# Perceptrons of a two-layer block: seven products of sums instead of eight in the up projections

## The chip, the cores and the metric

One core of one Trainium2 chip runs the whole program, in 32-bit floating point. The metric is the device time of one execution in microseconds, the median over runs; the profile comes from one further execution of the same program. TensorE multiplies matrices and accumulates in PSUM, VectorE and ScalarE work elementwise on SBUF and PSUM, GpSimd elementwise on SBUF, and SyncE issues most DMAs.

## The reference

The reference is two model blocks one after the other. The change lies in the second, at the end of each of its two layers, in a perceptron with a squared ReLU, after a normalization that scales and shifts by a condition:

```
def squared_relu_mlp(h, w1, w2):
    return jnp.square(jax.nn.relu(h @ w1)) @ w2
...
x = x + g2 * squared_relu_mlp(modulate(rms_norm(x, norm_mlp[i]), sh2, sc2), mlp_w1[i], mlp_w2[i])
if not last:
    ctx = ctx + cg2 * squared_relu_mlp(modulate(rms_norm(ctx, norm_mlp[i]), csh2, csc2), ...)
```

x is 512 tokens of 1024 features, ctx 256 tokens; w1 is 1024 x 4096 and w2 4096 x 1024. In layer 0 both streams go through the perceptron (768 columns), in layer 1 only x (512).

## The kernel before

Features lie on partitions, tokens along the free axis. A product in full precision is made of three (`mm3`, L266 to L270): each operand is split into a high part, rounded to TensorE's faster 32-bit format, and a low part, the rest; high x high, high x low and low x high are accumulated. ScalarE makes every high part (`split_hi`, L208; L776), VectorE every low part (`split_lo`, L223; `rest`, L805).

`mlp_layer` (L2763) runs one layer's perceptron. The 4096 inner features are cut into 16 chunks (CH2) of 256. A chunk has two up tiles of weights (128 x 1024: eight blocks of 128 input features for 128 inner features) and two down tiles. `up(c)` makes 2 x 8 x 3 products for each stream, 512 columns wide for x and 256 for ctx. ScalarE takes the ReLU from PSUM into `mid` (L771), VectorE squares it (L847), ScalarE and VectorE split the square into `a_hi` and `a_lo`. `down(c)` makes eight outputs of 128 features, each from 2 x 3 products per stream; VectorE evicts each output into x (and ctx) with its gate (L863). A new output may start in TensorE only when an earlier one is evicted: two outputs back in layer 0, four in layer 1 (`lag`).

Every engine has its order written out: up(0), then up(c) and down(c - 1) for c = 1 to 15, then down(15). An engine works strictly in its order, so an instruction that waits holds all behind it. Ahead of up(0) `Scales` normalizes: VectorE scales, ScalarE makes h_hi, VectorE h_lo (L565), and counts the low parts in `scales.lo_done`. TensorE's up(0) follows h block by block. In VectorE's down(c) the low part of the second half of the next chunk's square stands behind the second eviction, and the splits of weight tiles behind the fourth and the eighth. The chunks in the middle run in a loop of two, the first three and the last are written out.

`Stream` (L128) brings the weights: four raw slots, four pairs of split slots, SyncE refilling a raw slot when its low part is made. In these two stages GpSimd does nothing but add squares at the very end (`squares.add_all`, L433).

## Time and profile before

| | |
|---|---|
| median of 3 runs | 3829.97 us (3828.12 to 3833.89) |
| profiled execution | 3827.12 us |
| its span | 3825.3 us |
| TensorE busy | 3714.2 us, 97% |
| VectorE busy | 2414.8 us, 63% |
| ScalarE busy | 1390.5 us, 36% |
| GpSimd busy | 180.3 us, 5% |
| layer 0's perceptron, first product to the sums of squares behind it | 2469.55 to 3018.25 us of the span |
| layer 1's perceptron, first product to the store | 3465.22 to 3818.26 us |

The span is what the trace covers; the execution's time is 1.8 us more. Durations of TensorE's products overlap, since the next starts while one drains: what a product costs is read from one start to the next. A row of the order of time gives start, duration, engine (PE TensorE, PEld its weight loads, DVE VectorE, ACT ScalarE, POOL GpSimd), line, operation, out<-in, and in brackets how long the engine had been idle and what ended that. A row by line and shape gives the count, the busy time, the mean in ns, and the idle time ahead. A row of a stretch gives its length, then busy time and count of PE, PEld, DVE, ACT and POOL, the granted clock of TensorE as a share of full speed, the DMA share and GB/s.

### The profile page before, as it was taken

Reading aid. Unit: us, or ns where it says so; the run is one execution under the profiler, and the core shown is the slowest. Engines: PE = TensorE matmul, PEld = TensorE weight load, DVE = VectorE, ACT = ScalarE, POOL = GpSimd, SP = SyncE. Lnnn points to the kernel's source line nnn. Section 1 sums busy time; section 2 is a strip of 40 time slices with the busy share of each in tenths; the row PEclk is TensorE's granted clock in tenths of the full one; section 3 lists DMA queues with packets and bytes.
Section 4 is the critical chain, followed back from the end, with each engine's and each line's share of the span. In section 5 each row is a group of like instructions: output and inputs, shape, how many; then the busy total and the mean of one; then the engine's idle time right before and its main releaser. Section 6 shows DMA issues by size and latency. Waiting matters only on the chain. (4 is left out here: it accounts for less than half of the span.)

```text
span 3825.3 us, 52293 instructions
## 1 busy us (share of the span) xinstructions
PE 3714.2 (97%) x18922; PEld 3094.4 (81%) x18922; DVE 2414.8 (63%) x4342; ACT 1390.5 (36%) x2454; POOL 180.3 (5%) x364
## 2 busy tenths in 40 slices
PE   8999989999999999999999999999999999999999
PEld 6888777888888877888877898888888778687887
DVE  6767674767767667467665378454555574646655
ACT  4223354222422234432234477322222454534222
POOL 0000020000000001200000011100000100000000
PEclk9999999999999999999999999999999999999999
DMA  6443313443444321244431111121121110003332
GB/s 249 136 131 99 107 34 102 141 132 121 146 136 134 109 76 61 78 121 138 127 101 50 50 56 34 56 72 61 60 64 62 51 47 1 28 24 100 97 98 72
DMA packets 96011, 340.87 MB, mean 89 GB/s; under 512 B 10815, under 2 KB 13247, under 8 KB 95068
## 3 DMA queue, kind: packets, MB, share of 16 engines
q1 hardware_dynamic: 73728, 264.96, 22.0%
q0 software_dynamic: 17152, 63.66, 5.2%
q10 hardware_dynamic: 4956, 9.90, 0.7%
q8 instruction: 112, 1.84, 0.2%
q14 instruction: 63, 0.52, 0.0%
HBM read 335.64 MB, written 7.39 MB: 90 GB/s over the span
## 5 line engine op out<-in xcount | busy, mean ns | idle before, releaser
L268 PE MATMUL ps<-h_hi,w_hi 128*128 128x512 f32 (+1 forms) x2770 | 1065.6, 385 | 14.7 <-DVE w_lo L223 8.3
L269 PE MATMUL ps<-h_lo,w_hi 128*128 128x512 f32 (+1 forms) x2770 | 1054.8, 381 | 0.0
L270 PE MATMUL ps<-h_hi,w_lo 128*128 128x512 f32 (+1 forms) x2770 | 1054.1, 381 | 0.0
L268 PEld LDWEIGHTS ps<-h_hi,w_hi 128*128 128x128 f32 x2770 | 522.1, 188 | 122.7 <-DVE w_lo L223 12.9
L270 PEld LDWEIGHTS ps<-h_hi,w_lo 128*128 128x128 f32 x2770 | 521.8, 188 | 100.2
L269 PEld LDWEIGHTS ps<-h_lo,w_hi 128*128 128x128 f32 x2770 | 522.2, 189 | 99.1 <-issue 3.4
L223 DVE TENSOR_TENSOR w_lo<-w_first_raw,w_hi 128x1024 fp32r<-128x1024 f32 x243 | 297.1, 1223 | 310.5 <-ACT w_hi L208 310.4
L208 ACT ACTIVATE w_hi<-w_first_raw 128x1024 fp32r<-128x1024 f32 x241 | 254.8, 1058 | 650.4 <-PE ps L270 644.7
L223 DVE TENSOR_TENSOR w_lo<-w_raw,w_hi 128x1024 fp32r<-128x1024 f32 x185 | 226.3, 1223 | 364.3 <-ACT w_hi L208 364.3
L208 ACT ACTIVATE w_hi<-w_raw 128x1024 fp32r<-128x1024 f32 x185 | 195.8, 1059 | 573.9 <-PE ps L270 570.8
L268 PE MATMUL ps<-a_hi,w_hi 128*128 128x512 f32 x752 | 292.8, 389 | 6.7 <-DVE x L863 6.7
L269 PE MATMUL ps<-a_lo,w_hi 128*128 128x512 f32 x752 | 291.4, 387 | 0.0
L270 PE MATMUL ps<-a_hi,w_lo 128*128 128x512 f32 x752 | 291.3, 387 | 0.0
L268 PE MATMUL ps<-a_hi,w_early_hi 128*128 128x512 f32 x720 | 257.8, 358 | 3.3 <-DVE ctx_x L863 3.3
L269 PE MATMUL ps<-a_lo,w_early_hi 128*128 128x512 f32 x720 | 256.1, 356 | 0.0
L270 PE MATMUL ps<-a_hi,w_early_lo 128*128 128x512 f32 x720 | 255.2, 354 | 0.0
L863 DVE SCALAR_TENSOR_TENSOR x<-ps,x 128x512 f32<-128x512 f32 x352 | 229.3, 684 | 40.4 <-PE ps L270 40.3
L863 DVE SCALAR_TENSOR_TENSOR x<-ps,mod,x 128x512 f32<-128x512 f32 x256 | 188.0, 747 | 91.4 <-PE ps L270 91.4
L1109 ACT ACTIVATE arena<-arena,nm 128x768 f32<-128x768 f32 (+3 forms) x160 | 130.9, 818 | 171.2 <-DVE nm L1137 171.0
L268 PEld LDWEIGHTS ps<-a_hi,w_hi 128*128 128x128 f32 x752 | 141.3, 188 | 41.5 <-DVE x L863 10.2
L758 ACT ACTIVATE a_hi<-val 128x512 fp32r<-128x512 f32 x88 | 55.6, 632 | 323.2 <-DVE val L833 323.2
L270 PEld LDWEIGHTS ps<-a_hi,w_lo 128*128 128x128 f32 x752 | 141.3, 188 | 29.0
(334 smaller groups left out, 5602.5 us busy)
## 6 DMA issues: line engine op xcount, KB each, us to landing
w_first_raw<-in_w_first SPq DMA_DIRECT2D x213, 512.0 KB, 3.5
w_raw<-in_w_first SPq DMA_DIRECT2D x105, 512.0 KB, 3.5
shared<-in_w_ada POOLq DMA_DIRECT2D x96, 512.0 KB, 4.5
w_first_raw<-in_w_mlp SPq DMA_DIRECT2D x64, 512.0 KB, 3.5
w_raw<-in_w_mlp SPq DMA_DIRECT2D x64, 512.0 KB, 3.5
w_first_raw<-in_w_even SPq DMA_DIRECT2D x16, 512.0 KB, 3.5
near_stage<-in_near POOLq DMA_DIRECT2D x32, 256.0 KB, 2.9
w_first_raw<-in_w_odd SPq DMA_DIRECT2D x16, 512.0 KB, 3.6
```

The lines of the kernel that those rows point to most:

```text
L208: act.activation(self.slot(n)[0], self.raw(n), ACT.Copy).then_inc(self.hi_done, 1)
L223: dve.tensor_tensor(lo, self.raw(n), hi.bitcast(F32), ALU.subtract).then_inc(self.lo_done, 1)
L268: pe.matmul(out, lhs[0], rhs[0], start=start, stop=False)
L269: pe.matmul(out, lhs[0], rhs[1], start=False, stop=False)
L270: return pe.matmul(out, lhs[1], rhs[0], start=False, stop=stop)
L758: act.activation(self.hi[0][:, 2 * (c % 2) + j, :], self.val[0][:, j, :], ACT.Copy).then_inc(self.hi_done, 1)
L863: m = dve.scalar_tensor_tensor(out=stream["x"][:, o, :], in0=ps[:, self.down_bank(8 * c + o, s), 0:stream["n"]], scalar=self.gains(s, o), ...
L1109: act.activation(self.row(u, 0, n), self.row(u, 0, n), ACT.Exp, bias=tmp["nm"][:, u % 16:u % 16 + 1], scale=-1.0, accum_out=tmp["sums"][:, ...
```

## The change

A new class `Perceptron` takes the place of `Mlp` and `Stream` in `mlp_layer`. Chunks 0 to 2 are computed as before. For chunks 3 to 15 the tokens are cut into two halves (384 columns in layer 0, across the two streams; 256 in layer 1), the 1024 input features into two halves of four blocks, and the 256 inner features into two. The 2 x 2 blocks of weights and of h then need seven products of sums instead of eight of blocks (Winograd's form of Strassen's scheme): each product is four blocks of input features x three products, 12 of half the columns.

The four sums of h (`combination` 0 to 3) are made once per layer: GpSimd computes them in ten steps over 4 x half columns (`pool`), ScalarE and VectorE split them (`fold_high`, `fold_low`), at fixed places around chunks 1 to 3. GpSimd uses two arrays, a and b; before its sixth step it waits until sum 0 is split, before its ninth until sum 2 is.

The four sums of weights are made for every chunk by VectorE (`add`), two ahead of the evictions in down(c - 2) and two behind the first two evictions; the seven weight operands of 512 columns are split one behind each of the first seven evictions. The results are put together by ScalarE's copies out of PSUM (`keep`) and VectorE's additions (`combine`); VectorE takes ReLU and square in one operation (`square`). Some products accumulate on top of another in its bank (`BANKS`). The raw up tiles have two slots instead of sharing four, and SyncE loads a chunk's pair when all low parts of the chunk before are made; all chunks are written out, without a loop.

```diff
+class Perceptron:
...
+    BANKS = (0, 1, 2, 0, 2, 0, 3)
...
+    def moving(self, i, kk):
+        return [(self.quarter(part, 0, 0), self.quarter(part, 1, 0), self.combination(part, 0),
+                 self.combination(part, 1), self.quarter(part, 1, 1), self.combination(part, 2),
+                 self.combination(part, 3))[i][:, kk, :] for part in range(2)]
+    def source(self, i):
+        return (self.raw[:, 0, 0:512], self.raw[:, 0, 512:1024], self.raw[:, 1, 0:512], self.sums[1],
+                self.sums[2], self.sums[0], self.raw[:, 1, 512:1024])[i]
...
+    def pool(self, pool, scales):
+        q, (a, b) = (lambda part, k, m: self.quarter(part, k, m).bitcast(F32)), self.fold
+        done = [0]
+        def step(out, in0, in1, op):
+            if done[0]:
+                pool.wait_ge(self.folded, done[0])
+            pool.tensor_tensor(out, in0, in1, op).then_inc(self.folded, 1)
+            done[0] += 1
+        pool.wait_ge(scales.lo_done, len(scales.steps))
+        step(a, q(0, 0, 1), q(0, 0, 0), ALU.subtract)
+        step(a, a, q(1, 0, 1), ALU.add)
+        step(a, a, q(1, 0, 0), ALU.subtract)
+        step(b, q(0, 1, 1), a, ALU.subtract)
+        step(b, b, q(1, 1, 1), ALU.add)
+        pool.wait_ge(self.t_lo, 1)
+        step(a, q(0, 1, 1), q(0, 0, 1), ALU.subtract)
+        step(a, a, q(1, 1, 1), ALU.add)
+        step(a, a, q(1, 0, 1), ALU.subtract)
+        pool.wait_ge(self.t_lo, 3)
+        step(a, b, q(0, 1, 0), ALU.subtract)
+        step(a, a, q(1, 1, 0), ALU.subtract)
+    def add(self, dve, c, i):
+        n = 4 * (c - self.plain)
+        a11, a12, a21, a22 = self.source(0), self.source(1), self.source(2), self.source(6)
+        out, in0, in1, op = ((self.sums[0], a11, a21, ALU.subtract), (a21, a21, a22, ALU.add),
+                             (self.sums[1], a21, a11, ALU.subtract),
+                             (self.sums[2], a12, self.sums[1], ALU.subtract))[i]
+        if i == 0:
+            for r in range(2):
+                dve.wait_ge(self.up_in[r], 16 * c)
+            dve.wait_ge(self.up_lo, self.entry(c))
+            if c == self.plain:
+                dve.wait_ge(self.lo_done, 2)
+        else:
+            dve.wait_ge(self.added, n + i)
+        dve.tensor_tensor(out, in0, in1, op).then_inc(self.added, 1)
+    ADDED = {2: 2, 3: 3, 4: 4, 5: 1}
+    def fold_high(self, act, t):
+        act.wait_ge(self.folded, (3, 5, 8, 10)[t])
+        if t == 3:
+            act.wait_ge(self.used, 2 * self.plain)
+        act.activation(self.combination(0, t), self.fold[t == 1], ACT.Copy).then_inc(self.t_hi, 1)
+    def fold_low(self, dve, t):
+        dve.wait_ge(self.t_hi, t + 1)
+        dve.tensor_tensor(self.combination(1, t), self.fold[t == 1], self.combination(0, t).bitcast(F32),
+                          ALU.subtract).then_inc(self.t_lo, 1)
...
+    def up_high(self, act, e, i):
...
+        if i in self.ADDED:
+            act.wait_ge(self.added, 4 * (e - self.plain) + self.ADDED[i])
+        else:
+            act.wait_ge(self.up_in[i // 6], 16 * e)
+        if e > self.plain:
+            act.wait_ge(self.product, 7 * (e - 1 - self.plain) + i + 1)
+        elif i >= 4:
+            act.wait_ge(self.t_lo, 4)
+        else:
+            act.wait_ge(self.used, 2 * self.plain)
+        act.activation(self.Uh[:, self.place(e, i)], self.source(i), ACT.Copy).then_inc(self.up_hi, 1)
+    def up_low(self, dve, e, i):
+        dve.wait_ge(self.up_hi, self.entry(e) + i + 1)
+        src = self.source(i) if self.plain <= e < CH2 else self.raw[:, i, :]
+        dve.tensor_tensor(self.Ul[:, self.place(e, i)], src, self.Uh[:, self.place(e, i)].bitcast(F32),
+                          ALU.subtract).then_inc(self.up_lo, 1)
...
+            k = c - self.plain
+            for i, bank in enumerate(self.BANKS):
+                pe.wait_ge(self.up_lo, self.entry(c) + i + 1)
+                if i in (3, 4, 5):
+                    pe.wait_ge(self.kept, 4 * k + i - 2)
+                elif k == 0:
+                    pe.wait_ge(self.mid_done, 2 * self.plain)
+                elif i == 0:
+                    pe.wait_ge(self.kept, 4 * k)
+                else:
+                    pe.wait_ge(self.combined, 4 * (k - 1) + (0, 1, 2, 0, 0, 0, 4)[i])
+                for kk in range(4):
+                    w = slice(512 * i + 128 * kk, 512 * i + 128 * kk + 128)
+                    hi, lo = self.moving(i, kk)
+                    out = ps[:, bank, 0:self.half]
+                    first, last = kk == 0 and i not in (3, 4, 5), kk == 3
+                    pe.matmul(out, self.Uh[:, w], hi, start=first, stop=False, skip_group_check=True)
+                    pe.matmul(out, self.Uh[:, w], lo, start=False, stop=False, skip_group_check=True)
+                    m = pe.matmul(out, self.Ul[:, w], hi, start=False, stop=last, skip_group_check=True)
+                m.then_inc(self.product, 1)
...
+            done = 7 * (c - self.plain)
+            def keep(products, j, a, bank):
+                act.wait_ge(self.product, done + products)
+                act.activation(mid[:, j, a:a + half], ps[:, bank, 0:half], ACT.Copy).then_inc(self.kept, 1)
+            act.wait_ge(self.lo_done, 2 * c)
+            keep(1, 0, 0, 0)
+            self.down_high(act, c - 1, 0)
+            keep(3, 1, half, 2)
+            self.down_high(act, c - 1, 1)
+            keep(4, 0, half, 0)
+            keep(6, 1, 0, 0)
+            high(c, 0)
+            high(c, 1)
+        def down(c):
...
+            if c == 0:
+                self.fold_high(act, 2)
+            if c == 1:
+                self.fold_high(act, 3)
+            for i in range(self.parts_of(c + 2)):
+                self.up_high(act, c + 2, i)
...
+            if c == 1:
+                self.fold_high(act, 0)
+                self.fold_high(act, 1)
+            down(c - 1)
...
+            m00, m01, m10, m11 = (mid[:, j, a:a + half] for j in range(2) for a in (0, half))
+            self.down_low(dve, c - 1, 0)
+            combine(1, 2, 0, m00, ps[:, 1, 0:half], m00, ALU.add)
+            self.down_low(dve, c - 1, 1)
+            combine(3, 5, 0, m01, ps[:, 2, 0:half], m01, ALU.add)
+            square(0, 2)
+            combine(4, 6, 0, m11, m10, m11, ALU.add)
+            rest(c, 0)
+            combine(4, 7, 3, m10, m10, ps[:, 3, 0:half], ALU.subtract)
+            square(1, 4)
+        def down(c):
+            if c == 1:
+                self.fold_low(dve, 3)
+            adding = self.plain <= c + 2 < CH2
+            if adding:
+                self.add(dve, c + 2, 0)
+                self.add(dve, c + 2, 1)
+            for o in range(8):
+                dve.wait_ge(self.down_done, 8 * c + o + 1)
+                for s, x in enumerate(self.xs):
+                    m = dve.scalar_tensor_tensor(
+                        out=x["x"][:, o, :], in0=ps[:, self.down_bank(8 * c + o, s), 0:x["n"]],
+                        scalar=self.gains(s, o), in1=x["x"][:, o, :], op0=ALU.mult, op1=ALU.add)
+                m.then_inc(self.x_done, 1)
...
+                if o == 1 and c < CH2 - 1:
+                    rest(c + 1, 1)
+                if adding and o < 2:
+                    self.add(dve, c + 2, o + 2)
+                if c < CH2 - 1 and o < self.parts_of(c + 2):
+                    self.up_low(dve, c + 2, o)
+            if c == 0:
+                self.fold_low(dve, 2)
+        up(0)
+        for c in range(1, CH2):
+            up(c)
+            if c == 1:
+                self.fold_low(dve, 0)
+                self.fold_low(dve, 1)
+            down(c - 1)
...
-        xs = [{"n": T, "x": X}] + ([{"n": CT, "x": CX}] if layer < DEPTH - 1 else [])
-        for stream in xs:
-            stream["h"] = (sb(ctx, "h_hi", [128, KC, stream["n"]], F32R),
-                           sb(ctx, "h_lo", [128, KC, stream["n"]], F32R))
-        after = None if layer == DEPTH - 1 else (lambda r: io["w_odd"][r])
-        st = Stream(ctx, S, io["w_mlp"], 4, 4, 16 * (3 + 2 * layer), after, MLP_TILES, early.of(2 * layer))
...
         last = layer == DEPTH - 1
...
-        mlp = Mlp(ctx, S, st, 0, xs, False, gate(layer, 1), tail=squares,
-                  early=None if last else (lambda eng: early.high(eng, 1), lambda eng, n: early.low(eng, 1, n)))
...
+        mlp = Perceptron(ctx, S, xs, early.of(2 * layer), True, gate(layer, 1), scratch, squares,
+                         None if last else (lambda eng: early.high(eng, 1), lambda eng, n: early.low(eng, 1, n)))
...
-                st.load(sp, layer * MLP_TILES)
+                mlp.load(sp, layer * MLP_TILES, None if last else (lambda r: io["w_odd"][r]))
 
             @block.gpsimd
...
+                mlp.pool(pool, scales)
```

## Rows read from the trace of the kernel before

**Rows 1.** The page, part 1: busy us (share of the span), instructions, by engine.

```profile
PE 3714.2 (97%) x18922; PEld 3094.4 (81%) x18922; DVE 2414.8 (63%) x4342; ACT 1390.5 (36%) x2454; POOL 180.3 (5%) x364
```

**Rows 2.** One chunk, layers 0, 1: us, then busy PE, PEld, DVE, ACT, POOL.

```profile
2806.83:2840.92 34.09, 33.88 (x193) 29.59 (x192) 17.51 (x29) 7.64 (x12) 0.00 (x0) 1.00 0.20 62
...
3653.38:3675.14 21.76, 21.76 (x97) 18.03 (x96) 12.89 (x16) 6.47 (x8) 0.00 (x0) 1.00 0.32 97
```

**Rows 3.** Order of time, TensorE, layer 0: start, us, instruction [idle before, releaser].

```profile
2489.74 0.40 PE L268 MATMUL ps<-h_hi,w_hi 128*128 128x512 f32 x1
...
2503.55 0.28 PE L268 MATMUL ps<-h_hi,w_hi 128*128 128x256 f32 x1
...
2506.42 0.40 PE L268 MATMUL ps<-a_hi,w_early_hi 128*128 128x512 f32 x1
...
2511.04 0.50 PE L268 MATMUL ps<-a_hi,w_early_hi 128*128 128x512 f32 x1 [0.26 <-DVE ctx_x L863]
...
2523.73 0.40 PE L268 MATMUL ps<-h_hi,w_hi 128*128 128x512 f32 x1
```

**Rows 4.** Order of time, TensorE, layer 1: up(1), down(0), up(2) begin.

```profile
3479.30 0.39 PE L268 MATMUL ps<-h_hi,w_hi 128*128 128x512 f32 x1
...
3490.18 0.39 PE L268 MATMUL ps<-a_hi,w_early_hi 128*128 128x512 f32 x1
...
3501.06 0.39 PE L268 MATMUL ps<-h_hi,w_hi 128*128 128x512 f32 x1
```

**Rows 5.** Order of time, TensorE, products of 384 columns elsewhere.

```profile
409.23 0.69 PE L268 MATMUL ps<-w_hi,h_hi 128*128 128x384 f32 x1 [2.12 <-DVE w_lo L223]
...
417.54 0.34 PE L269 MATMUL ps<-w_lo,h_hi 128*128 128x384 f32 x1
...
418.78 0.34 PE L270 MATMUL ps<-w_hi,h_lo 128*128 128x384 f32 x1
```

**Rows 6.** Groups by line and shape, VectorE: count, busy us, mean ns, idle.

```profile
L805 DVE TENSOR_TENSOR a_lo<-val,a_hi 128x512 fp32r<-128x512 f32 x152 | 104.5, 687 | 62.5 <-ACT a_hi L758 33.5 <-ACT a_hi L776 28.9
...
L563 DVE TENSOR_TENSOR ckv_lo<-arena,ckv_hi 128x768 fp32r<-128x768 f32 x2 | 1.9, 960 | 0.0
...
L223 DVE TENSOR_TENSOR w_lo<-w_raw,w_hi 128x1024 fp32r<-128x1024 f32 x185 | 226.3, 1223 | 364.3 <-ACT w_hi L208 364.3
...
L863 DVE SCALAR_TENSOR_TENSOR x<-ps,mod,x 128x512 f32<-128x512 f32 x256 | 188.0, 747 | 91.4 <-PE ps L270 91.4
...
L863 DVE SCALAR_TENSOR_TENSOR ctx_x<-ps,mod,ctx_x 128x256 f32<-128x256 f32 x128 | 60.8, 475 | 0.0
```

**Rows 7.** Order of time, VectorE and GpSimd side by side.

```profile
2451.07 1.23 DVE L263 TENSOR_TENSOR w_early_lo<-w_first_raw,w_early_hi 128x1024 fp32r<-128x1024 f32 x1 [3.94 <-ACT w_early_hi L259]
...
2452.22 2.32 DVE L263 TENSOR_TENSOR w_early_lo<-w_first_raw,w_early_hi 128x1024 fp32r<-128x1024 f32 x1
...
2451.27 2.19 POOL L433 TENSOR_TENSOR arena<-arena 128x512 f32<-128x512 f32 x1
```

**Rows 8.** Order of time, ScalarE, after the end of up(1), layer 0.

```profile
2506.68 1.06 ACT L208 ACTIVATE w_hi<-w_raw 128x1024 fp32r<-128x1024 f32 x1 [4.11 <-PE ps L270]
```

**Rows 9.** Groups by line and shape, GpSimd.

```profile
L2017 POOL TENSOR_TENSOR scratch<-bias_bc,topk 128x512 f32<-128x512 f32 x8 | 10.2, 1272 | 6.4 <-issue 4.2 <-DVE nm L1137 1.9
...
L2017 POOL TENSOR_TENSOR scratch<-bias_bc,topk 128x256 f32<-128x256 f32 x8 | 5.8, 725 | 6.5 <-PE ps L1094 6.0
```

**Rows 10.** Order of time, VectorE: last low parts of h, both layers.

```profile
2488.33 0.48 DVE L565 SCALAR_TENSOR_TENSOR h_lo<-scratch,mod,h_hi 128x256 fp32r<-128x256 f32 x1 [0.18 <-ACT h_hi L544]
...
3475.61 1.62 DVE L565 SCALAR_TENSOR_TENSOR h_lo<-scratch,mod,h_hi 128x512 fp32r<-128x512 f32 x2
```

**Rows 11.** Groups by line and shape, ScalarE.

```profile
L208 ACT ACTIVATE w_hi<-w_raw 128x1024 fp32r<-128x1024 f32 x185 | 195.8, 1059 | 573.9 <-PE ps L270 570.8 <-DMA w_raw<-in_w_first 3.2
...
L776 ACT ACTIVATE a_hi<-val 128x512 fp32r<-128x512 f32 x64 | 40.5, 632 | 92.4 <-DVE val L847 92.4
```

**Rows 12.** A stretch after TensorE stood idle: us, busy by engine, PEclk.

```profile
409.00:411.00 2.00, 1.77 (x6) 1.77 (x7) 0.17 (x1) 0.00 (x0) 0.00 (x0) 0.50 0.32 53
```

More of the change, by code:

```diff
@@ L2774, in mlp_layer @@
-                scratch = sb(ctx, "scratch", [128, 7, T])
-                roots = [(scratch[:, 0, :], scratch[:, 1, :]), (scratch[:, 2, 0:CT], scratch[:, 2, CT:2 * CT])]
-                scales = Scales(S, scaled_parts(xs, layer, 1, roots), [scratch[:, k, :] for k in (4, 5, 6)], True)
-                last = layer == DEPTH - 1
-                squares = None if last else Squares(S, stats_temps(scratch.rearrange("p a n -> p (a n)"), xs), xs, 4)
-                mlp = Mlp(ctx, S, st, 0, xs, False, gate(layer, 1), tail=squares,
-                          early=None if last else (lambda eng: early.high(eng, 1), lambda eng, n: early.low(eng, 1, n)))
+                last = layer == DEPTH - 1
@@ new lines, in mlp_layer @@
+                xs = [{"n": T, "x": X}] + ([] if last else [{"n": CT, "x": CX}])
+                scratch = sb(ctx, "scratch", [128, 6 * T])
+                squares = None if last else Squares(S, stats_temps(scratch, xs), xs, 4)
+                mlp = Perceptron(ctx, S, xs, early.of(2 * layer), True, gate(layer, 1), scratch, squares,
+                                 None if last else (lambda eng: early.high(eng, 1), lambda eng, n: early.low(eng, 1, n)))
+                row = lambda k: scratch[:, T * k:T * k + T]
@@ L2781, in mlp_layer @@
+                roots = [(row(0), row(1)), (row(2)[:, 0:CT], row(2)[:, CT:2 * CT])]
+                scales = Scales(S, scaled_parts(xs, layer, 1, roots), [row(k) for k in (3, 4, 5)], True)
                 at = (5, 6) if last else (11, 13)
-                highs = {m: [lambda eng, n=n: st.split_hi(eng, n)] for n, m in enumerate(at, 2)}
-                lows = {m: [lambda eng, n=n: st.split_lo(eng, n)] for n, m in enumerate(at, 2)}
+                highs = {m: [lambda eng, n=n: mlp.up_high(eng, 1, n)] for n, m in enumerate(at)}
@@ L2784, in mlp_layer @@
+                lows = {m: [lambda eng, n=n: mlp.up_low(eng, 1, n)] for n, m in enumerate(at)}
                 with nc.Block(no_gpsimd_drain=True) as block:
```

192 lines of the change are left out of this document (added).

## The prediction

> **What bounds the kernel now.** The page's first part comes first [rows 1]: TensorE is busy for 97% of the span, so a change pays only where it shortens TensorE's own sequence or the waits in it. Next the busy time of one chunk of each perceptron [rows 2]: in layer 0 a chunk takes 34.09 us, VectorE busy 17.51 of it, GpSimd nothing; in layer 1 it takes 21.76 us, VectorE 12.89. The reader is to see that VectorE has 16.6 and 8.9 us free per chunk. Then TensorE's order of time, for what a product of each width costs from start to start. In layer 0 `up(1)` runs from 2489.74 to 2506.42, 16.68 us, and its last 24 products of 256 columns from 2503.55, 0.120 us each [rows 3]. In layer 1 `up(1)` runs from 3479.30 to 3490.18: 48 products of 512 columns, 0.227 us each [rows 4]. `down(0)` takes 17.31 us in layer 0, with a wait at its third output for VectorE's eviction of the first, and 10.88 us without a wait in layer 1 [rows 3, 4].
>
> **Fewer columns.** For thirteen chunks (3 to 15) 96 products (48 of 512 columns, 48 of 256) become 84 of 384 in layer 0, and 48 of 512 become 84 of 256 in layer 1. A line through 0.120 and 0.227 gives 0.1735 us for 384 columns; elsewhere such products start 1.24/7 = 0.177 us apart [rows 5]. I take 0.175: 84 x 0.175 = 14.70 us, 1.98 less than 16.68; the ends are 14.57 and 14.87. In layer 1 84 x 0.1196 = 10.05, 0.83 less than 10.88. Over 13 chunks this gives 25.7 us (23.5 to 27.4) and 10.8 us.
>
> **VectorE in a steady chunk.** A two-input pass over 512, 768 or 1024 columns takes 0.687, 0.960, 1.223 us, an eviction of an output 0.747 + 0.475 us in layer 0 [rows 6]; a pass that waits for no result starts 0.08 us before the end of the one before (1.23 long, next start 1.15 later [rows 7]). From the line through them 384 columns take 0.55. The new order in layer 0 after the seventh product, from 0.25 us after TensorE's last product (2506.42 to 2506.68 [rows 3, 8]): combination 0.58, square 0.87, two weight sums 0.72 + 0.60, eviction 1.06, third sum and first low part 1.21, eviction 1.06, rest 0.87, fourth sum and second low part 1.21, third eviction 1.14. That is 9.3 us; TensorE wants its fifth output at 4 x 2.10 = 8.4 and gets it at about 9.7. The downs 1 to 13 so take 18.1 us instead of 17.35: 13 x 0.75 = 9.7 us lost. In layer 1 an eviction is 0.747 and TensorE runs four outputs ahead: the third eviction ends at about 7.8 us, wanted at 8.16, so nothing is lost, with 0.3 us to spare. Bounds: 0 and 25 us in both layers together (rival D).
>
> **The folding, once per layer.** GpSimd makes the four sums of h in ten steps of 4 x 384 (layer 1: 4 x 256) columns. Such passes are not in the trace at that width; 512 and 256 columns take 1.272 and 0.725 us [rows 9], so 1536 take 3.45 and 1024 2.36 us, an estimate from these (ends for 1536: 1.76, VectorE's own pace [rows 6], and 4.7, where each step waits out a VectorE pass of 1024 columns). The steps start when the last low part of h is done, 2488.8 and 3477.2 [rows 10], and everything that follows hangs on two places.
> First, steps 1 to 5 run beside `up(0)` and `up(1)`. A GpSimd pass and a VectorE pass with two SBUF inputs don't overlap in the trace: VectorE's pass at 2452.22 takes 2.32 us instead of 1.223 and ends 1.1 us after the GpSimd pass begun at 2451.27, which takes 2.19 instead of 1.272 because of the VectorE pass begun at 2451.07 [rows 7]. They alternate. So in layer 0 VectorE's square and rest of chunk 0 (two streams each: four passes) and the next square each wait out a step: the fifth step ends at 2488.8 + 5 x 3.45 + 4 passes (2.2) = 2508.3, the rest of chunk 0 at 2511.3 (before it was ready long ahead), the first down low part at 2512.5. `down(0)` wants both: it starts at 2512.5 instead of 2506.4. Behind them come ScalarE's and VectorE's work on chunk 1, to 2518.5.
> Second, `down(0)` itself. ScalarE's fold_high(0), fold_high(1), 1.5 us each (1.058 for 1024, 0.632 for 512 [rows 11]), end at 2521.3, VectorE's fold_low(0) and (1), 1.76 each, at 2521.8 and 2523.4; only behind them stand the evictions, so the third output starts at 2524.5. Step 6 overwrites the array that fold_low(0) reads; it starts when fold_low(1) lets it, 2523.4, and steps 6 to 8 end at 2533.8. ScalarE stands at fold_high(2) until then, and behind it stand the high parts of chunk 2's weights: first at 2536.3. VectorE waits for that one after its first eviction, low part to 2537.5, and evicts the second output by 2538.6: TensorE's fourth output starts there, 12 us after the third ended. One more rest and low part: the fifth at 2541.7, and four outputs of 2.10: `down(0)` ends at 2550.2 instead of 2523.7. Cost 26.4 us.
> Layer 1, the same way with 2.36 us steps and one stream: step 5 ends at 3491.8, `down(0)` starts at 3493.0 instead of 3490.2; fold_low(0) ends at 3500.0, steps 6 to 8 at 3508.3, the first high part at 3510.3, the second eviction at 3512.3, `down(0)` at 3517.5 instead of 3501.1. Cost 16.4 us.
> In `down(1)` fold_high(3) and fold_low(3) (steps 9 and 10 are long done) stand ahead of the evictions: 1.5 + 1.76 us more in the chain above, 4.5 us in layer 0 beyond the steady loss; in layer 1 1.06 + 1.22 with the room of four outputs, 2.7 us.
> Idle TensorE also loses its clock: after 2.12 us without work the granted clock was 0.50 (1.2 GHz) for the two microseconds from 409; at 417 products start 0.177 us apart again, a spacing for which the other level, 2.4 GHz, is needed [rows 5, 12]. Most of such a slow stretch lies here before the next wait; I put 2 us (0 to 6) for all.
>
> On the two engines' port the Trainium skill (SBUF — State Buffer, section "Who interferes with whom") has a stronger rule than the rows show: the shared port pair is locked for a whole instruction and the loser fully blocks, but only VectorE passes with two SBUF inputs (or in a two-port mode) are caught. The trace agrees with the first half: 2.32 us is 1.09 us of waiting and a full pass of 1.22, not two passes at half speed. By the second half the evictions and combinations, which read PSUM, would go free; no row here shows that, and the walk above has none beside a GpSimd step. By this rule the sum stands as it is below; were the port shared at half speed, it would come out near rival B.
>
> **DMAs and instructions.** The 512 KB loads of weights stay 62 per layer, in pairs. SyncE issues a chunk's up tiles once the seven low parts of the chunk before are made, which is over 9 us before the first weight sum wants them; the others as before. TensorE's loop becomes straight-line: the spacing of `up(1)`, already written out before the loop, is that of the loop, so nothing is put for it.
>
> **Sum.** Layer 0: 25.7 - 9.7 - 26.4 - 4.5 = -14.9. Layer 1: 10.8 - 16.4 - 2.7 = -8.3. Clock -2. Together 25 us slower. On the profiled execution, 3827.12 us (span 3825.3 and 1.8 around it), that is 3852; it lies 2.85 under the median of the runs, 3829.97, on which I predict 3855.
>
> **Rivals.**
> A is the forecast: GpSimd's steps hold ScalarE, VectorE and the second engine's port in `down(0)`. 3855.
> B: VectorE's passes find gaps between GpSimd's steps, so that only steps 6 to 8 cost. `down(0)` then starts on time, and ends 16 and 10 us late: 8.4 us slower, 3838. For it: the steps are chained by waits. Against it: on the port they alternate strictly [rows 7].
> C, the other side: the ten steps are short enough to lie under TensorE's first two ups. The two `down(0)` then keep only ScalarE's and VectorE's folding, some 8 us, instead of 42.8, and the kernel is faster: 36.5 - 9.7 - 8 - 7.2 = 11.6 us, 3818. A step works in both places, about 5.6 times in each layer's delay, 9.4 us for each microsecond of a layer 0 step; it decides under some 0.8 us a step. Against it: 0.725 us for a sixth of the columns [rows 9].
> D: VectorE is late in every chunk. If each of the 14 passes of the chain above waits for the end of the one before, 14 x 0.08 = 1.1 us more in each of 13 downs, and 0.8 in layer 1 after its room of 0.3: 3870 with layer 0 alone, 3880 with both. For it: the new passes wait on semaphores of VectorE's own; against it: most of those were raised passes before.
>
> **How the numbers follow.** A 0.58, B 0.14, C 0.08, D 0.16, and 0.04 for none of them, split between no change and faster. About 0.2%, 7.7 us, is what a measurement of this kernel can tell from no change. Slower by more: nearly all of A, D and half of B, 0.80. Within: the other half of B, a little of A and half of the rest, 0.10. Faster: C and the other half of the rest, 0.10. The range leaves out C, the far half of D, and the edges of B: 3834 to 3874.
>
> **What would show it.** Right: in each layer one `down(0)` with two idle stretches of TensorE, the longer about 12 (layer 0) and 8 to 9 us (layer 1), ended by VectorE's eviction, with ScalarE idle until a GpSimd step; steps of about 3.5 and 2.4 us; passes of VectorE over 3 us between 2489 and 2508; ups of 14.7 and 10.05 us; a chunk of about 32.8 us in layer 0 and 20.9 in layer 1. Wrong: steps under 2 us, a `down(0)` under 20 us in layer 0, or a steady chunk of layer 0 over 34 us, in which case the loss is in the loop and not at its start.

## The result: 20 us slower, and the profile after

Over the runs the changed kernel takes 3849.48 us (3844.63 to 3851.8) against 3829.05 of the kernel before on the same chip: 20.4 us slower by the medians. The ratio on record is 1.0042, 95% interval 1.0023 to 1.006, which is 16 us (9 to 23). 25 were predicted, a little more than that. The profiled execution took 3844.63 us, its span 3842.8.

The page's part 1 (busy us, share, instructions) answers to [rows 1]:

```profile
PE 3686.3 (96%) x19234; PEld 3109.7 (81%) x19234; DVE 2602.7 (68%) x4624; ACT 1446.3 (38%) x2586; POOL 246.8 (6%) x384
```

TensorE is busy for 28 us less, and the kernel is longer: the saving is there, and waits have taken more. One chunk of each perceptron, as in [rows 2]:

```profile
2848.08:2880.81 32.73, 31.88 (x182) 29.46 (x181) 23.73 (x37) 9.31 (x15) 0.00 (x0) 1.00 0.18 65
3655.37:3676.35 20.98, 20.98 (x134) 19.09 (x132) 18.54 (x30) 8.46 (x15) 0.00 (x0) 1.00 0.30 101
```

In the loop each chunk is shorter (34.09 and 21.76 before), with VectorE busy 23.7 and 18.5 us of it. The loss is at the start of each perceptron. TensorE there in order of time, layer 0 (`down(0)`, its two late outputs, `up(2)`, `down(1)`; it answers to [rows 3]) and layer 1 (`down(0)` and its late outputs; [rows 4]):

```profile
2509.17 0.47 PE L268 MATMUL ps<-a_hi,w_early_hi 128*128 128x512 f32 x1 [3.70 <-DVE w_early_lo L2959]
...
2520.66 0.80 PE L268 MATMUL ps<-a_hi,w_early_hi 128*128 128x512 f32 x1 [5.51 <-DVE ctx_x L3141]
...
2534.71 0.80 PE L268 MATMUL ps<-a_hi,w_early_hi 128*128 128x512 f32 x1 [10.12 <-DVE ctx_x L3141]
...
2546.71 0.40 PE L268 MATMUL ps<-h_hi,w_hi 128*128 128x512 f32 x1
...
2563.39 0.40 PE L268 MATMUL ps<-a_hi,w_early_hi 128*128 128x512 f32 x1
...
3500.48 0.47 PE L268 MATMUL ps<-a_hi,w_early_hi 128*128 128x512 f32 x1 [1.85 <-DVE w_early_lo L2959]
...
3509.23 0.47 PE L268 MATMUL ps<-a_hi,w_early_hi 128*128 128x512 f32 x1 [3.06 <-DVE x L3141]
...
3519.49 0.79 PE L268 MATMUL ps<-a_hi,w_early_hi 128*128 128x512 f32 x1 [8.51 <-DVE x L3141]
```

`down(0)` takes 2546.71 - 2509.17 = 37.5 us in layer 0 (17.3 before), 25.4 in layer 1 (10.9), each with two idle stretches that an eviction ends. What stands behind the evictions, GpSimd, VectorE and ScalarE in order of time in layer 0:

```profile
2487.78 3.50 POOL L2868 TENSOR_TENSOR spare<-h_hi 128x1536 f32<-128x1536 f32 x1 [27.31 <-DVE h_lo L565]
...
2517.96 4.90 POOL L2868 TENSOR_TENSOR spare<-h_hi 128x1536 f32<-128x1536 f32 x1 [10.02 <-DVE t_lo L2911]
2522.94 6.94 POOL L2868 TENSOR_TENSOR spare<-spare,h_lo 128x1536 f32<-128x1536 f32 x2
```

```profile
2496.20 4.25 DVE L3102 TENSOR_TENSOR scratch<-scratch 128x768 f32<-128x768 f32 x1
...
2504.56 4.46 DVE L2959 TENSOR_TENSOR w_early_lo<-w_first_raw,w_early_hi 128x1024 fp32r<-128x1024 f32 x1
...
2516.13 3.43 DVE L2911 TENSOR_TENSOR t_lo<-spare,t_hi 128x1536 fp32r<-128x1536 f32 x2 [2.29 <-ACT t_hi L2907]
2519.47 0.74 DVE L3141 SCALAR_TENSOR_TENSOR x<-ps,mod,x 128x512 f32<-128x512 f32 x1
...
2532.38 1.23 DVE L2946 TENSOR_TENSOR w_lo<-w_raw,w_hi 128x1024 fp32r<-128x1024 f32 x1 [11.77 <-ACT w_hi L2929]
```

```profile
2529.91 1.48 ACT L2907 ACTIVATE t_hi<-spare 128x1536 fp32r<-128x1536 f32 x1 [12.45 <-POOL spare L2868]
```

Read backwards: TensorE at 2534.71 waits for an eviction, which stands in VectorE's queue behind the low part at 2532.38; that waits for ScalarE, which stood 12.45 us at the copy of the third sum, until GpSimd's eighth step ended (2522.94 + 6.94). Earlier, a square that takes 0.95 us alone took 4.25, a low part 4.46 instead of 1.23.

Stages by the starts of TensorE's products, us (layer 0 / layer 1; "four" is `up(0)` to `down(1)`, the sum over both layers less the 145.8 of before is "lost"):

| kernel | up(0)+up(1) | down(0) | down(1) | later ups | later downs | four | lost |
|---|---|---|---|---|---|---|---|
| before | 36.87 / 24.96 | 17.31 / 10.88 | 17.31 / 10.88 | 16.69 / 10.88 | 17.33 / 10.88 | 88.2 / 57.6 | - |
| changed | 40.73 / 26.93 | 37.54 / 25.43 | 22.80 / 13.68 | 14.57 / 10.07 | 18.17 / 10.91 | 117.8 / 76.9 | 48.9 |

Whole layers, first product to the start of `down(14)`: 513.10 to 525.14 us and 329.60 to 338.75, 21.2 us more together.

### The profile page after: what moved, and what is told of

The parts are those of the page before. It is cut to its first block and busy times, and to the rows that moved or that the text cites. A ratio compares the mean times of both kernels' runs of the same rounds, so it can differ in the third digit from the quotient of the medians.

```text
span 3842.8 us, 52603 instructions
## 1 busy us (share of the span) xinstructions
PE 3686.3 (96%) x19234; PEld 3109.7 (81%) x19234; DVE 2602.7 (68%) x4624; ACT 1446.3 (38%) x2586; POOL 246.8 (6%) x384
## 3 DMA queue, kind: packets, MB, share of 16 engines
q1 hardware_dynamic: 73728, 264.96, 20.4%
## 5 line engine op out<-in xcount | busy, mean ns | idle before, releaser
L268 PE MATMUL ps<-h_hi,w_hi 128*128 128x512 f32 x2146 | 844.7, 394 | 13.9 <-DVE w_lo L223 7.5
L269 PE MATMUL ps<-h_lo,w_hi 128*128 128x512 f32 x2146 | 833.8, 389 | 0.0
L270 PE MATMUL ps<-h_hi,w_lo 128*128 128x512 f32 x2146 | 833.6, 388 | 0.0
L268 PEld LDWEIGHTS ps<-h_hi,w_hi 128*128 128x128 f32 x2146 | 404.6, 189 | 105.6 <-DVE w_lo L223 12.1
L269 PEld LDWEIGHTS ps<-h_lo,w_hi 128*128 128x128 f32 x2146 | 404.7, 189 | 83.5 <-issue 3.4
L270 PEld LDWEIGHTS ps<-h_hi,w_lo 128*128 128x128 f32 x2146 | 404.2, 188 | 83.9
L208 ACT ACTIVATE w_hi<-w_raw 128x1024 fp32r<-128x1024 f32 x121 | 128.0, 1058 | 322.9 <-PE ps L270 319.9
L223 DVE TENSOR_TENSOR w_lo<-w_raw,w_hi 128x1024 fp32r<-128x1024 f32 x121 | 147.9, 1222 | 110.7 <-ACT w_hi L208 110.7
L268 PEld LDWEIGHTS ps<-a_hi,w_early_hi 128*128 128x128 f32 x720 | 138.1, 192 | 77.4 <-issue 24.0
```

What stands on the lines that cost most here:

```text
L208: act.activation(self.slot(n)[0], self.raw(n), ACT.Copy).then_inc(self.hi_done, 1)
L223: dve.tensor_tensor(lo, self.raw(n), hi.bitcast(F32), ALU.subtract).then_inc(self.lo_done, 1)
L268: pe.matmul(out, lhs[0], rhs[0], start=start, stop=False)
L269: pe.matmul(out, lhs[0], rhs[1], start=False, stop=False)
L270: return pe.matmul(out, lhs[1], rhs[0], start=False, stop=stop)
```

## The experiments

Each was timed in five rounds beside the kernel before; the time stands with its ratio to that. Layer 0's perceptron starts between 2464.6 and 2480.9 us in these profiles, behind code that all kernels share, so differences of some us are read from the stages. Two theories explain the same delay. **Queue**: ScalarE's and VectorE's instructions stand behind waits for GpSimd's steps. **Port**: GpSimd's and VectorE's passes take turns, and VectorE's lengthened passes are late.

**One copy moved.**

```diff
 def down(c):                       # ScalarE
-    if c == 0: self.fold_high(act, 2)
     if c == 1: self.fold_high(act, 3)
     for i in range(self.parts_of(c + 2)): self.up_high(act, c + 2, i)
+    if c == 0: self.fold_high(act, 2)
```

> One part of the changed order is undone: in the first down projection of each perceptron ScalarE issues the two high parts of chunk 2's weights ahead of its copy of the third sum of h, not behind it. Queue theory (the stalls come from ScalarE's and VectorE's instructions standing in their queues behind waits for GpSimd's fold steps): the second idle stretch of down(0), 10.1 us in layer 0 and some 8 us in layer 1, goes; the first (5.5 us) and the late start of down(0) (3.9 and 2.0 us) stay. Layer 0's down(0) falls from 37.5 to some 27 us, layer 1's from 25.4 to 17 or 18 us, and the time from 3849.5 to about 3831 us. Port theory (GpSimd and VectorE take turns on a common port, and VectorE's lengthened operations are what TensorE waits for): nothing of this moves by more than 3 us, about 3849 us.

3846.26 us (1.0045, 1.0032 to 1.0059): the queue theory's 18 us didn't come. ScalarE no longer stands ahead of the weights' high parts, and VectorE's passes of `down(0)`, now early, run beside the steps (VectorE, then TensorE, in order of time):

```profile
2517.36 3.41 DVE L2946 TENSOR_TENSOR w_lo<-w_raw,w_hi 128x1024 fp32r<-128x1024 f32 x1
...
2524.86 4.43 DVE L2946 TENSOR_TENSOR w_lo<-w_raw,w_hi 128x1024 fp32r<-128x1024 f32 x1
```

```profile
2530.49 0.77 PE L268 MATMUL ps<-a_hi,w_early_hi 128*128 128x512 f32 x1 [6.25 <-DVE ctx_x L3141]
```

The 10.12 us wait became one of 6.25, and `down(1)` of layer 0 became 1.2 us longer: the port took the place of the queue.

**Steps unwaited.** The copies of the sums, `fold_high` and `fold_low`, read a quarter of h in place of the sums; GpSimd's steps stay. What is left of the waits for them stands in `down(1)`, where those steps are long done.

```diff
-    act.wait_ge(self.folded, (3, 5, 8, 10)[t])
...
-    act.activation(self.combination(0, t), self.fold[t == 1], ACT.Copy)
+    act.activation(self.combination(0, t), self.quarter(0, 0, 0).bitcast(F32), ACT.Copy)
```

> The changed kernel's orders, GpSimd's ten steps too, but ScalarE's and VectorE's copies take a quarter of h in place of the sums (the sums are left out of the products), so they don't wait for GpSimd. What is left of the delay of down(0) and down(1) is then the port's and the copies' own. Port theory: down(0) stays at 33 to 36 us in layer 0 and 22 to 24 in layer 1, the time at 3840 to 3847 us. Queue theory (the wait for the steps is what costs): down(0) falls to 22 and 14 us, the time to about 3825 us.

3847.45 us (1.0041); four stages 116.4 / 74.6, `down(0)` 34.9 / 23.1. These are the port theory's numbers, with the same last wait of 6.25 us as above.

**No steps.** The same, and `pool` makes no step.

> As the run with the steps unwaited, and GpSimd's steps are gone too (the sums are left out of the products): no wait, no port, only the copies in their old places. Both theories: up(0)+up(1) at 36.9 and 24.9 us; of down(0) what the four copies' places in the queues alone cost, 20 to 23 us in layer 0 and 13 to 15 in layer 1; about 3814 us. If down(0) stays over 28 us, neither the port nor the wait is the cause but the order of the copies against the evictions.

3820.21 us (0.9969, 0.9955 to 0.9984); four stages 100.0 / 62.9, 17.1 us lost, `down(0)` 23.0 / 13.4. What is left is the new order by itself. In layer 0 `down(0)` has one wait, for an eviction behind the low parts of two copies (VectorE, then TensorE, in order of time), and the stage, as a window, a granted clock of 0.93 (the third number from the end):

```profile
2511.48 3.43 DVE L2898 TENSOR_TENSOR t_lo<-h_hi,t_hi 128x1536 fp32r<-128x1536 f32 x2 [2.29 <-ACT t_hi L2894]
```

```profile
2516.01 0.79 PE L268 MATMUL ps<-a_hi,w_early_hi 128*128 128x512 f32 x1 [4.59 <-DVE ctx_x L3128]
```

```profile
2507.07:2530.08 23.01, 18.42 (x99) 15.83 (x97) 15.24 (x20) 8.79 (x9) 0.00 (x0) 0.93 0.13 46
```

`down(1)` still takes 23.5 and 13.7: its loss had nothing to do with GpSimd, whose last steps are long done in the changed kernel. In layer 0 its one long wait is for an eviction that stands behind the fourth copy's low part and two weight sums:

```profile
2555.36 0.80 PE L268 MATMUL ps<-a_hi,w_early_hi 128*128 128x512 f32 x1 [4.25 <-DVE ctx_x L3128]
```

**Copies for steps.**

```diff
-    pool.tensor_tensor(out, in0, in1, op).then_inc(self.folded, 1)
+    pool.tensor_copy(out, q(0, 0, 1)).then_inc(self.folded, 1)
+    pool.wait_ge(self.folded, done[0] + 1)
+    pool.tensor_copy(out, q(0, 0, 0)).then_inc(self.folded, 1)
```

> The changed kernel's orders and waits, but each of GpSimd's steps is two plain copies of a quarter of h (one source in SBUF instead of two; the sums are left out of the products). From the 128-column copy (0.31 us) and the sums of 256 and 512 columns, two copies of 1536 columns should take about the 3.5 us of one undisturbed step. If the alternation needs two sources on GpSimd's side, only the waits stay: VectorE's square, rest and low parts have their usual lengths, layer 0's down(0) is 25 to 30 us with the second idle stretch of 6 to 7 us, the time about 3833 us. If a copy holds the port as a sum does, the lengthened operations and 3849 us stay.

3842.07 us (1.0024); four stages 113.7 / 73.1. Neither expectation held: a copy holds the port too, only for less long. GpSimd, then VectorE:

```profile
2500.44 1.47 POOL L2870 COPY spare<-h_hi 128x1536 f32<-128x1536 f32 x1
...
2504.11 2.08 POOL L2870 COPY spare<-h_hi 128x1536 f32<-128x1536 f32 x1
```

```profile
2504.78 2.21 DVE L3104 TENSOR_TENSOR scratch<-scratch 128x768 f32<-128x768 f32 x1
```

The square waits 2.21 - 0.95 = 1.26 us, beside sums of 3.5 to 4 us it waited 1.4 to 3.3. `up(0)`+`up(1)` was on time again (36.87 / 24.92), but `down(0)` had an 8.5 us wait behind the steps. A wait alone without the port was still wanted:

**Memsets for steps.** As above, with `pool.memset(out, 0.0)` twice.

> As the run with copies (orders and waits of the changed kernel), but each step is two memsets of the step's result: GpSimd reads nothing (the sums are left out of the products). The Trainium skill (SBUF — State Buffer, section Who interferes with whom) says that VectorE's passes with two SBUF inputs meet a GpSimd instruction that reads SBUF, not one that only writes it. If that holds here, VectorE's square, rest and low parts keep their 0.95 and 1.22 us and up(0)+up(1) takes 36.9 and 24.9 us, and what down(0) loses beyond the run without steps (23.0 and 13.4 us) is the wait for GpSimd alone. Wait theory (the wait alone is enough): at 1.5 us a memset the sixth to eighth steps end some 15 us into down(0), ScalarE stands until then, TensorE's fourth output waits 5 us or more; down(0) 28 to 33 us in layer 0, 17 to 21 in layer 1. Port-only theory: down(0) as in the run without steps, within 1 us.

3836.96 us (1.0021, 1.0013 to 1.003); four stages 110.2 / 70.2, `down(0)` 33.1 / 20.7. GpSimd, VectorE, ScalarE and TensorE:

```profile
2498.07 1.39 POOL L2870 MEMSET spare<- 128x1536 f32 x1
```

```profile
2498.31 0.96 DVE L3104 TENSOR_TENSOR scratch<-scratch 128x768 f32<-128x768 f32 x1 [1.74 <-ACT scratch L3045]
```

```profile
2528.98 1.48 ACT L2909 ACTIVATE t_hi<-spare 128x1536 fp32r<-128x1536 f32 x1 [9.06 <-POOL spare L2870]
```

```profile
2533.77 0.80 PE L268 MATMUL ps<-a_hi,w_early_hi 128*128 128x512 f32 x1 [6.87 <-DVE ctx_x L3143]
```

Beside memsets VectorE keeps its length, as the Trainium skill (SBUF — State Buffer, "Who interferes with whom") has it, `up(0)`+`up(1)` is on time (36.86 / 24.92), and ScalarE's wait holds `down(0)` back. So the lost time of the four stages is: the new order alone 17.1 us; with the port 45.2, 28.1 more; with the wait 34.6, 17.5 more (at 2.8 us a step, not 3.5); with both 48.9. The two don't add, they stand for each other: of the 31.8 us that both bring, removing the wait alone wins 3.7 and removing the port alone 14.3, 18.0 together.

**Short steps, old order.** Each step in four instructions of 384 (256) columns.

```diff
-    pool.tensor_tensor(out, in0, in1, op).then_inc(self.folded, 1)
+    for k in range(4):
+        pool.tensor_tensor(out[:, k, :], in0[:, k, :], in1[:, k, :], op).then_inc(self.folded, 1)
```

> The changed kernel with the same split alone; orders and waits are the changed kernel's. Two-causes theory (wait in the queue and port each hold down(0), and either alone is enough): the late start of down(0) falls (up(0)+up(1) from 40.7 to 37 to 38 us), but the second idle stretch of down(0) stays at 8 to 10 us as with the copies, down(0) at 34 to 37 us; about 3843 us. Port-only theory: VectorE's operations come back near their lengths and down(0) falls below 30 us, the time below 3835 us.

3847.95 us (1.0036); four stages 117.4 / 77.0. VectorE's passes are shorter, `down(0)` starts on time (36.86) and lasts 41.0 us, more than either theory had: GpSimd's steps end later by turns, and ScalarE stands at two of them. VectorE, then TensorE:

```profile
2490.35 1.76 DVE L3103 TENSOR_TENSOR scratch<-scratch 128x768 f32<-128x768 f32 x1
```

```profile
2517.71 0.80 PE L268 MATMUL ps<-a_hi,w_early_hi 128*128 128x512 f32 x1 [10.87 <-DVE ctx_x L3142]
...
2531.13 0.79 PE L268 MATMUL ps<-a_hi,w_early_hi 128*128 128x512 f32 x1 [9.39 <-DVE ctx_x L3142]
```

**Folding off the queues.** GpSimd waits for chunk 0's activations; the copies stand later.

```diff
+    pool.wait_ge(self.lo_done, 2)
     step(a, q(0, 0, 1), q(0, 0, 0), ALU.subtract)
...
# ScalarE: fold_high(0), (1) behind up_high(2, 1); (2) in up(2); (3) ahead of up_high(3, 4)
# VectorE: fold_low(0), (1) behind down(0)'s third and fifth evictions; (2) in up(2); (3) behind down(1)'s fourth
```

> All ten fold steps remain, but nobody stands in a queue for them: GpSimd starts after chunk 0's activations are split, ScalarE's and VectorE's copies of the sums stand behind chunk 2's weight parts (sums 1 and 2), in up(2) (sum 3) and amid chunk 3's weight parts (sum 4). Queue theory: layer 0's down(0) 17.3 to 19 us (37.5 before), down(1) 18 to 20 (22.8), up(0)+up(1) back to 37 (40.7); layer 1's down(0) 11 to 13 (25.4), down(1) 11 to 12 (13.7); about 44 us less, 3805 us. Port theory: the steps now run beside the squares, the rests and the weight parts of up(1), down(0) and up(2), which become just as late; no more than half is got back, about 3825 us or above.

3825.96 us (1.0, 0.999 to 1.0009); four stages 99.3 / 68.9: 26.5 of the 44 us, nearer to the port theory's half. What is left reads as the port's, as in the run of both orders below: TensorE waits 4.62 us for an eviction behind a square that takes 4.18 us beside a step.

**Weight sums spread.**

```diff
-    if adding and o < 2: self.add(dve, c + 2, o + 2)
-    if c < CH2 - 1 and o < self.parts_of(c + 2): self.up_low(dve, c + 2, o)
+    if adding and o in (0, 2): self.add(dve, c + 2, 2 + o // 2)
+    if adding and o > 0: self.up_low(dve, c + 2, o - 1)
...
```

> VectorE's order in the down projections that also make weight sums: the third sum stands behind the first eviction, the fourth behind the third, and each low part one eviction later. Order theory: layer 0's steady down projection is 0.83 us too long because four sums, two evictions and two low parts stand in VectorE's queue before TensorE's third pair of banks is freed; spread out, the 13 steady downs of layer 0 fall from 18.17 to about 17.35 us, layer 1 (10.9 us, no loss there) stays, the time falls by about 10.7 us to 3839 us. Throughput theory (VectorE simply has more work in the down projection than fits): the steady downs stay at 18.1 to 18.2 us and the time at 3849 us.

3836.89 us (1.0021): the twelve later downs of layer 0 take 17.11, 12.7 us less together. Order, not throughput. In the changed kernel the third eviction starts 2871.07 - 2862.65 = 8.4 us after `down` begins, and TensorE's fifth output waits (first two fences: VectorE, TensorE); here 7.2 us after (2605.33), and none waits:

```profile
2871.07 0.75 DVE L3141 SCALAR_TENSOR_TENSOR x<-ps,mod,x 128x512 f32<-128x512 f32 x1
```

```profile
2872.36 0.47 PE L268 MATMUL ps<-a_hi,w_early_hi 128*128 128x512 f32 x1 [0.85 <-DVE ctx_x L3141]
```

```profile
2612.55 0.74 DVE L3141 SCALAR_TENSOR_TENSOR x<-ps,mod,x 128x512 f32<-128x512 f32 x1
```

**Both orders.**

> The orders of the two kernels before it together. Queue and order theories: their gains add, 44 and 10.7 us, to about 3795 us, which is 34 us (0.9%) under the kernel before the change, near the sum of what the shorter up projections alone give (36.5 us less 2 to 4 us). Port and throughput theories: 3825 us or above, no faster than the kernel before by more than 0.2%.

3810.47 us (0.9957, 0.9943 to 0.997): faster than before, by half of what queue and order theories wanted. `down(0)` 26.6 / 18.0, held by a square beside a step (VectorE, TensorE):

```profile
2505.14 4.18 DVE L3105 TENSOR_TENSOR scratch<-scratch 128x768 f32<-128x768 f32 x1
```

```profile
2510.43 0.50 PE L268 MATMUL ps<-a_hi,w_early_hi 128*128 128x512 f32 x1 [4.62 <-DVE ctx_x L3142]
```

**Short steps in both orders.**

> The best order with GpSimd's steps (folding off the queues, weight sums spread, 3810 us), but each step is four instructions of a quarter of the columns (384 in layer 0, 256 in layer 1: about 1.0 and 0.73 us each, from the sums of that size in the trace of before). In the run with copies, VectorE's square took 2.2 us beside copies of 1.47 us, and 3.3 to 4.3 us beside sums of 3.5 us: hand-over theory, VectorE waits for the end of the GpSimd instruction under way. It then waits about 1 us each time instead of 2.3 to 3.3, layer 0's down(0) falls from 26.6 to some 21 us, layer 1's from 18.0 to some 14.5, the time by about 9 us to 3801. Share theory (the two engines share the port by columns, whatever the instructions): VectorE's lengths and the 3810 us stay.

3810.89 us (0.9945): no gain, where 9 us were expected; four stages 100.4 / 67.8. VectorE's low part waits less, but GpSimd's eight quarter steps take 11.38 us beside it, 8.3 as two whole ones (VectorE, GpSimd):

```profile
2511.10 2.06 DVE L2948 TENSOR_TENSOR w_lo<-w_raw,w_hi 128x1024 fp32r<-128x1024 f32 x1 [0.54 <-ACT w_hi L2931]
```

```profile
2502.64 11.38 POOL L2869 TENSOR_TENSOR spare<-spare,h_lo 128x384 f32<-128x384 f32 x8
```

So the sums come later, and the queue is back: ScalarE's copy of the second sum stands 9.8 us for the fifth step, VectorE's low part behind that copy 4.31, and TensorE for an eviction behind both (VectorE, TensorE):

```profile
2526.89 2.17 DVE L2913 TENSOR_TENSOR t_lo<-spare,t_hi 128x1536 fp32r<-128x1536 f32 x1 [4.31 <-ACT t_hi L2909]
```

```profile
2530.17 0.63 PE L268 MATMUL ps<-a_hi,w_early_hi 128*128 128x512 f32 x1 [4.14 <-DVE ctx_x L3143]
```

Passes do wait for the instruction under way (hand-over). In layer 1 `down(0)` fell as that theory wanted, 18.0 to 13.2 us, and `down(1)` lost it again, 14.3 to 18.8.

**VectorE makes the sums.** In both orders, GpSimd has no steps; `fold_steps` issues the same ten on VectorE.

```diff
# VectorE, up(c), behind down_low(c - 1, j)
+    if c == 1: self.fold_steps(dve, (0, 3)[j], (3, 5)[j])
+    if c == 2 and j: self.fold_low(dve, 2)
+    if c == 2: self.fold_steps(dve, (5, 8)[j], (8, 10)[j])
```

> VectorE makes the ten fold steps itself, in the idle time of up(1) (five) and up(2) (five); GpSimd has none; the copies of the sums stand as in the run with the folding off the queues, and the weight sums are spread. Port theory: with one engine at the sums nothing is lengthened; layer 0's down(0) is 17.3 to 19 us (26.6 with GpSimd's steps in the same order), down(1) 17.3 to 18.6, layer 1's 11 to 12.5 and 11 to 12; the time is some 18 us under that run's 3810, 3792 us, about 1% under the kernel before the change. Overload theory: ten steps of 1.75 us more in VectorE's queue push the squares of up(1) and up(2) back and what is gained in the down projections is lost in the next ones; 3805 to 3815 us.

3808.3 us (0.9934, 0.9913 to 0.9955); four stages 95.3 / 63.5, 8.2 us better than both orders with GpSimd. `down(0)` is 20.9 / 14.3; steps take 1.75 us. But three of them ahead of a square, and two ahead of the next, hold `down(0)`'s first evictions, and `down(1)` rose from 18.6 to 20.8. The stages bear out half of the port theory; the time is within the overload theory's range.

**The same, placed by the trace.**

```diff
-    if c == 1: self.fold_steps(dve, (0, 3)[j], (3, 5)[j])
+    if c == 1: self.fold_steps(dve, (0, 1)[j], (1, 4)[j])
...
# step 5 behind down(0)'s fourth eviction; fold_low(2) ahead of down_low(1, 1); down(1)'s four weight sums behind its first four evictions
```

> VectorE makes the fold steps as in the earlier run of that kind (3808 us), but they are placed by the idle stretches read in its trace: one ahead of up(1)'s first square (2.2 us idle there), three behind it (5 us idle), one in down(0), five in up(2); the third sum's low part ahead of a weight part; down(1)'s first two weight sums behind its first evictions. Placement theory: down(0) falls from 20.9 to about 19 us and down(1) from 20.8 to about 18.5 in layer 0, from 14.3 to 12.5 and 13.3 to 12.3 in layer 1; about 7 us less, 3801 us. If VectorE's total of work around these stages is the limit, the sum of the four stages stays within 2 us of 95.3 and 63.5 us.

3795.71 us (0.9901, 0.9886 to 0.9916): the fastest, 37 us under the kernel before in the same rounds. Four stages 93.2 / 61.5, `down(0)` 20.0 / 13.0, `down(1)` 19.7 / 12.7: 4.0 of the 7 us expected. The medians of the two runs differ by more, 12.6 us, and what made the rest is not shown: in the two profiles, which differ by 9.3 us, layer 0's perceptron starts 9.1 us earlier here, behind code that both share. `down(0)` of layer 0 as a window:

```profile
2508.68:2528.69 20.01, 17.84 (x98) 14.99 (x97) 18.56 (x23) 7.43 (x8) 0.00 (x0) 1.00 0.15 53
```

VectorE is busy 18.56 of 20.01 us, and 19.27 of 19.68 in `down(1)`: what remains of the loss, 9.0 us in both layers together, goes with its load.

## Why the prediction was right

**Fewer columns**: 14.57 and 10.07 us an up (14.70 and 10.05), the gain at the upper end of the term.

**VectorE in a steady chunk**: 18.17 (18.1), nothing in layer 1 (10.91), the fifth output 9.7 us after the start (2872.36 - 2862.65), as walked. The run with the sums spread shows that this was order: 12.7 us that the change need not have lost.

**The folding**: steps of 3.50 us where nothing ran beside (3.45), and 2.40 in layer 1 (2.36); the alternation; ScalarE at `fold_high(2)`; the waits at the named places. The delay of `down(0)`, late start and length together, is 24.1 and 16.5 us (26.4 and 16.4), `down(1)` 4.6 and 2.8 beyond the steady loss (4.5 and 2.7). The alternation ahead of `down(0)` was overpriced: square and rest are one pass of 768 columns over both streams, not one for each, so `down(0)` started 3.9 us late in layer 0 and not 6.1, in layer 1 2.0 and not 2.8. From its start on it lasted 37.5 us in layer 0, as walked (37.7). Both delays, the slower clock in them, make 40.6 us, where the terms were 42.8 and 2 for the clock: some 4 us too much.

**The clock**: the idle stretches of layer 0, 5.5 and 10.1 us, came out shorter than walked (the longer 12), because TensorE was slower ahead of them. `down(0)` as a window of either layer:

```profile
2509.17:2546.71 37.54, 21.91 (x96) 18.51 (x97) 18.15 (x23) 10.57 (x11) 11.76 (x3) 0.73 0.15 56
...
3500.48:3525.91 25.43, 13.86 (x49) 10.51 (x49) 13.00 (x16) 8.48 (x10) 7.96 (x3) 0.73 0.24 82
```

The same products kept TensorE busy for 17.05 and 10.88 us before, at a granted clock of 1.00, so they took 4.9 and 3.0 us more. But what is lost ahead of a wait that another engine ends costs nothing: that wait only gets shorter. What counts is what follows the last wait of each `down(0)` (windows in layer 0; then TensorE's next output there, and the seventh and eighth in layer 1):

```profile
2534.71:2537.90 3.19, 3.19 (x9) 2.61 (x10) 3.00 (x4) 0.00 (x0) 0.00 (x0) 0.52 0.09 19
2538.31:2546.71 8.40, 8.40 (x50) 7.37 (x49) 4.57 (x8) 1.06 (x1) 0.00 (x0) 1.00 0.27 108
```

```profile
2538.31 0.39 PE L268 MATMUL ps<-a_hi,w_early_hi 128*128 128x512 f32 x1
...
3522.22 0.63 PE L268 MATMUL ps<-a_hi,w_early_hi 128*128 128x512 f32 x1
...
3524.53 0.40 PE L268 MATMUL ps<-a_hi,w_early_hi 128*128 128x512 f32 x1
```

The output begun at 2534.71 took 3.60 us instead of 2.10, but the next would have waited for an eviction until 2537.8 anyhow; in layer 1 two outputs took 5.04 us instead of 2.7, and the second would have waited for one until 3521.9. An estimate from these times is 0.5 us in layer 0 and 1.3 in layer 1, so the term of 2 us was about right, for the reason that stands with it. That layer 1's 16.5 us meets the 16.4 is luck in part: the walk was 1.2 us too long, and the clock, put apart, added 1.3.

**What was not seen**: forecast A put queue and port in one walk, which gave the time but not what either is worth alone. B dropped the port and kept the wait, and the memsets, which do just that, gave B's numbers: `down(0)` started on time and took 15.8 and 9.8 us longer than before (16 and 10), and the kernel was 8 us slower (8.4). Part of that is luck, since their steps take 2.8 us and B's 3.45. No rival priced the wait alone away, which wins 3.7 us. And `down(1)`'s loss, and a fifth of `down(0)`'s (5.7 + 2.5 of 40.6), stays without any step of GpSimd. In the trace of the changed kernel no engine's wait in the four stages ends with a load, so the fewer slots for raw tiles play no part there.

**The rule on the port**: a pass waits for the other engine's instruction to end, then runs at full pace, and an eviction (0.74 us at 2519.47, beside the step begun at 2517.96) goes free. The Trainium skill (SBUF — State Buffer, "Who interferes with whom") says both; the trace agrees. The prediction's walk did have an eviction beside a step, the first one beside step 6, though it says that it has none; it was priced as free, which held.

## What to carry to other kernels

Work given to an idle engine is paid where it meets the busy ones: through the port, and through every instruction that stands in a queue behind a wait for it. When removing one suspected cause moves little, remove the other too before dropping the theory; here the port stood in for the wait almost wholly, and the wait for the port by more than half. The slower engine's free time was not worth its turns in any order tried: VectorE itself, in idle stretches read from the trace, did the same sums in half the time per step, and with the weight sums spread turned +0.4% into -1.0%. No run placed GpSimd's steps as closely by the trace, so how near they could come is open.

## What the hardware showed that was not expected

- GpSimd's plain copies hold up VectorE's two-input passes as its sums do (0.95 to 2.21 us beside copies of 1.47); its memsets don't (0.96).
- The delay of a VectorE pass follows the length of GpSimd's instruction: squares of 0.95 us took up to 1.77 beside quarter steps, 2.22 beside copies and 4.25 beside whole steps.
- After an idle stretch of 10.12 us TensorE's granted clock was 0.52 for 3.2 us, nearly all at the 1.2 GHz level, and then 1.00, the 2.4 GHz level; in the two `down` stages of the last kernel, with no wait of TensorE over 1.6 us, it was 1.00 throughout.
- The length of the wait alone did not decide it: after 4.62 us idle at the same place the first product took 0.50 us with both orders (2510.43), and 0.80 with the folding off the queues alone:

```profile
2512.73 0.80 PE L268 MATMUL ps<-a_hi,w_early_hi 128*128 128x512 f32 x1 [4.62 <-DVE ctx_x L3142]
```
